# The input projection of an encoder layer: x loaded in runs of 32 tokens and transposed in squares of 32 by VectorE, with the rows of w_in permuted to match

## The diff under test

From the second block on, x is loaded so that partition 32a + k holds token k of each run of 32 and the a-th quarter (256) of its features; each piece moved is 1 KB, and four DMAs replace one. VectorE transposes eight times a block, 128 x 512 elements in squares of 32 x 32, in place of TensorE's 32 tiles. The features then lie on the partitions in another order, so the rows of w_in and the gain are permuted: the load of w_in becomes 32 DMAs of 32 rows, the gain is put together by 16 small copies on GpSimd. A token's squares now lie on four partitions: ScalarE makes 16 sums of 256 elements, and one small matmul with a 0/1 matrix (same_row, made by GpSimd) adds the four and hands them to all. The scale is a tensor_tensor with a broadcast operand in place of a tensor_scalar. The first block is still transposed by TensorE, from a copy x_rows that is written in the permuted order.

```diff
--- before.py
+++ after.py
@@ -55,6 +55,10 @@
 DveFeed = namedtuple("DveFeed", "make_t rest_of_a rest_of_w u_sums up_of_odd second_tile rest")
 SpFeed = namedtuple("SpFeed", "first_weights second_weights rest")
 PeFeed = namedtuple("PeFeed", "first_tile rest")
+
+
+SQUARE = 32
+ROWS = P // SQUARE
...
+        self.gain_rows = sb("gain_rows", [P, KT], F32, small + 800)
+        self.same_row = sb("same_row", [P, P], F32, small + K)
+        self.norm_blocks = [sb(f"{name}_blocks", [P, HALF // SQUARE], F32, small + K + 512 + 64 * i)
+                            for i, name in enumerate(("sumsq", "var", "std", "tmp", "rstd"))]
+        self.x_rows = sb("x_rows", [P, 4, D], F32, above + 16 * K)
+        self.x_turned = sb("x_turned", [P, 4, HALF], F32, self.folds_at)
         self.gain2_loaded = sem("gain2_loaded")
         self.w_out_raw = [sb(f"wout_raw{i}", [P, 2, 4, HALF], F32, above + 16 * K * i) for i in range(2)]
         self.pool_chain = sem("pool_chain")
@@ -324,6 +334,11 @@
     dve.wait_ge(chain, done + 4)
 
 
+def by_square(ap):
+
+    return ap.rearrange("p (c a i) -> p a c i", a=ROWS, i=SQUARE)
+
+
 def project_in(nc, ctx, ahead, mixer, pooled, x, w_in, g1, ident, z_scr, table, channel, w_fourier, edge):
 
 
@@ -339,12 +354,21 @@
     WIDE = HALF + PAD
     junk, eye, gain, warm = ahead.junk, ahead.eye1, ahead.gain1, ahead.warm
     sumsq, var, std, tmp, rstd = ahead.norm1
+    sumsq_blocks, var_blocks, std_blocks, tmp_blocks, rstd_blocks = ahead.norm_blocks
...
+    NBLK = HALF // SQUARE
+    RUN = D // ROWS
+    norm_bank = ahead.bank[7]
...
+    constants_made = sem("constants_made1")
+    GAIN_MADE = DMA + ROWS * ROWS
...
     def sync(sp):
         def load_x(j, slot):
-            sp.dma_start(xin[slot][:, :, :],
-                         x[bass.ds(j * HALF, HALF), :].rearrange("(t p) d -> p t d", p=P)).then_inc(x_loaded[slot], DMA)
+            rows = x[bass.ds(j * HALF, HALF), :].rearrange("(b k) (a e) -> a k b e", k=SQUARE, a=ROWS)
+            for a in range(ROWS):
+                sp.dma_start(xin[slot][a * SQUARE:(a + 1) * SQUARE, :, :].rearrange("p q (b e) -> p (q b) e", e=RUN),
+                             rows[a]).then_inc(x_loaded[slot], DMA)
 
         def store_z(j, c):
             sp.wait_ge(z_staged, j * KT + c + 1)
@@ -375,9 +405,10 @@
         for t in range(4):
             sp.dma_start(xin[0][:, t, :], x[t * P:(t + 1) * P, :]).then_inc(x_first[t], DMA)
         sp.dma_start(eye[:, :], ident).then_inc(const_loaded, DMA)
-        sp.dma_start(gain[:, :], g1).then_inc(const_loaded, DMA)
         for d in range(KT):
-            sp.dma_start(w_raw[:, d, :], w_in[d * P:(d + 1) * P, :]).then_inc(ahead.row_loaded[d], DMA)
+            for a in range(ROWS):
+                first = a * RUN + d * SQUARE
+                sp.dma_start(w_raw[a * SQUARE:(a + 1) * SQUARE, d, :], w_in[first:first + SQUARE, :]).then_inc(ahead.row_loaded[d], DMA)
         load_x(1, 1)
         sp.dma_start(edges[:, :], edge).then_inc(edge_loaded, DMA)
         with sp.Fori(0, NJ // 2 - 1) as it:
@@ -399,7 +430,22 @@
             store_z(NJ - 1, c)
 
     def gpsimd(pool):
+        for a in range(ROWS):
+            for m in range(ROWS):
+                pool.wait_ge(constants_made, DMA + a * ROWS + m)
+                pool.tensor_copy(gain[a * SQUARE:(a + 1) * SQUARE, :].rearrange("p (t m) -> p m t", m=ROWS)[:, m, :],
+                                 gain_rows[m * SQUARE:(m + 1) * SQUARE, 2 * a:2 * a + 2]).then_inc(constants_made, 1)
+        pool.wait_ge(constants_made, GAIN_MADE)
         pooled.begin(pool)
+        pool.wait_ge(const_loaded, DMA)
+        blocks = [slice(a * SQUARE, (a + 1) * SQUARE) for a in range(ROWS)]
+        pool.tensor_tensor(same_row[:, blocks[0]], eye[:, blocks[0]], eye[:, blocks[1]], ALU.add).then_inc(constants_made, 1)
+        for a in range(2, ROWS):
+            pool.wait_ge(constants_made, GAIN_MADE + a - 1)
+            pool.tensor_tensor(same_row[:, blocks[0]], same_row[:, blocks[0]], eye[:, blocks[a]], ALU.add).then_inc(constants_made, 1)
+        pool.wait_ge(constants_made, GAIN_MADE + ROWS - 1)
+        for a in range(1, ROWS):
+            pool.tensor_copy(same_row[:, blocks[a]], same_row[:, blocks[0]]).then_inc(constants_made, 1)
         pool.wait_ge(edge_loaded, DMA)
         for j in range(NJ):
             for g in range(4 if j < NJ - 1 else 3):
@@ -407,29 +453,35 @@
                 pooled.group(pool, j, g)
 
     def scalar(act):
-        def squares(j, n, slot):
-
-            first = isinstance(j, int) and j == 0
-            if not first:
-                act.wait_ge(x_loaded[slot], n * DMA)
+        def first_squares():
+
             for t in range(4):
-                if first:
-                    act.wait_ge(x_first[t], DMA)
+                act.wait_ge(x_first[t], DMA)
                 if t:
-                    act.wait_ge(squares_done, j * 4 + t)
-                act.activation(junk[:, :], xin[slot][:, t, :], ACT.Square,
-                               accum_out=sumsq[:, slot, t:t + 1]).then_inc(squares_done, 1)
-                if first and t % 2:
+                    act.wait_ge(squares_done, t)
+                act.activation(junk[:, :], xin[0][:, t, :], ACT.Square,
+                               accum_out=sumsq[:, 0, t:t + 1]).then_inc(squares_done, 1)
+                if t % 2:
                     act.wait_ge(var_ready, t // 2 + 1)
                     act.activation(std[:, 0, t - 1:t + 1], var[:, 0, t - 1:t + 1], ACT.Sqrt).then_inc(std_ready, 1)
-            if not first:
-                act.wait_ge(var_ready, j + 2)
-                act.activation(std[:, slot, :], var[:, slot, :], ACT.Sqrt).then_inc(std_ready, 1)
-
-        def round_h(j, slot, d):
+
+        def squares(j, loads, slot):
+
+            act.wait_ge(x_loaded[slot], loads)
+            for b in range(NBLK):
+                q, run = b // 4, slice(b % 4 * RUN, (b % 4 + 1) * RUN)
+                act.wait_ge(squares_done, 4 + (j - 1) * NBLK + max(b - 3, 0))
+                act.activation(junk[:, run], xin[slot][:, q, run], ACT.Square,
+                               accum_out=sumsq_blocks[:, b:b + 1]).then_inc(squares_done, 1)
+
+        def root(j):
+            act.wait_ge(var_ready, j + 2)
+            act.activation(std_blocks[:, :], var_blocks[:, :], ACT.Sqrt).then_inc(std_ready, 1)
+
+        def round_h(j, slot, d, first=False):
 
             act.wait_ge(transposed, j * KT + d + 1)
-            act.activation(h_hi[slot][:, d, :], t_ps[d % 4][:, :], ACT.Identity,
+            act.activation(h_hi[slot][:, d, :], (t_ps[d % 4] if first else x_turned[:, d % 4, :])[:, :], ACT.Identity,
                            scale=gain[:, d:d + 1]).then_inc(h_hi_done, 1)
 
         def stage_z(j, c, first=False):
@@ -450,10 +502,12 @@
             staged.then_inc(z_staged, 1)
 
         def step(j, n_next, slot, first=False):
-            squares(j + 1, n_next, 1 - slot)
+            squares(j + 1, n_next * ROWS * DMA + slot * DMA, 1 - slot)
             before = 5 if first else 3
             for c in range(before):
                 stage_z(j, c, first)
+                if c == before - 1:
+                    root(j + 1)
             for k in range(max(KT - before, 4)):
                 for d in range(2 * k, min(2 * k + 2, KT)):
                     round_h(j + 1, 1 - slot, d)
@@ -461,23 +515,24 @@
                     stage_z(j, before + k, first)
 
 
+        act.dma_start(gain_rows[:, :], g1).then_inc(constants_made, DMA)
         act.wait_ge(warm_ready, 1)
         act.activation(warm
...
-        squares(0, 0, 0)
+        first_squares()
         for d in range(KT):
-            act.wait_ge(ahead.row_loaded[d], DMA)
+            act.wait_ge(ahead.row_loaded[d], ROWS * DMA)
             act.activation(w_hi[:, d, :], w_raw[:, d, :], ACT.Copy).then_inc(w_hi_done, 1)
             if d == 0:
                 act.wait_ge(rstd_chain, 2 * 4)
                 for side, done in ((slice(0, HALF), left_scaled), (slice(HALF, D), xn_ready)):
-                    act.activation(xin[0][:, 2, side], xin[0][:, 2, side], ACT.Copy, scale=rstd[:, 0, 2:3]).then_inc(done, 1)
-                act.wait_ge(const_loaded, 2 * DMA)
-            round_h(0, 0, d)
+                    act.activation(by_square(x_rows[:, 2, side]), row_part(2, side), ACT.Copy, scale=rstd[:, 0, 2:3]).then_inc(done, 1)
+                act.wait_ge(constants_made, GAIN_MADE)
+            round_h(0, 0, d, first=True)
         step(0, 1, 0, first=True)

...
     def vector(dve):
-        def rows_norm(slot, tiles, count, squares, scaled=None):
+        def rows_norm(tiles, count, squares):
 
             dve.wait_ge(squares_done, squares)
-            dve.tensor_scalar(var[:, slot, tiles], sumsq[:, slot, tiles], 1.0 / D, EPS, ALU.mult, ALU.add).then_inc(var_ready, 1)
+            dve.tensor_scalar(var[:, 0, tiles], sumsq[:, 0, tiles], 1.0 / D, EPS, ALU.mult, ALU.add).then_inc(var_ready, 1)
             dve.wait_ge(std_ready, count + 1)
```

(111 more changed lines are left out.)

## What the kernel has to compute

```python
def rmsnorm(x, g):
    r = lax.rsqrt(jnp.mean(x * x, axis=-1, keepdims=True) + EPS)
    return x * r * g

def encoder_layer(x, norm1_g, w_in, w_fourier, w_pool, pool_scale, w_out, norm2_g, w_gate, w_up, w_down):
    h = rmsnorm(x, norm1_g)
    z = h @ w_in
    za, zb = halves of z           # 512 columns each
    ya = fourier_mix(za, w_fourier)
    yb = pool_mix(zb, w_pool, pool_scale)
    x = x + jnp.concatenate([ya, yb], axis=-1) @ w_out
    h = rmsnorm(x, norm2_g)
    return x + (jax.nn.silu(h @ w_gate) * (h @ w_up)) @ w_down
```

## Baseline

| | before |
|---|---|
| median of 3 runs | 2533.81 us (2533.08 to 2534.22) |
| profiled execution, its own time | 2533.81 us |
| its span in the profile | 2532.0 us |
| TensorE (PE) busy | 2517.0 us, 99% |
| VectorE (DVE) busy | 1640.9 us, 65% |
| ScalarE (ACT) busy | 941.3 us, 37% |
| GpSimd (POOL) busy | 141.6 us, 6% |
| share of the last chain on PE | 96% |

### Its profile

How to read it: one execution, slowest core, us unless ns; L and a number is a source line. 1 busy time by engine, 2 the same in 40 slices (tenths; PEclk the granted TensorE clock), 3 DMA queues, 4 the chain that set the end, 5 groups by cost and what they waited for, 6 DMA issues and landing times.

```text
span 2532.0 us, 32753 instructions
## 1 busy us (share of the span) xinstructions
PE 2517.0 (99%) x11493; PEld 2091.2 (83%) x11493; DVE 1640.9 (65%) x2608; ACT 941.3 (37%) x1672; POOL 141.6 (6%) x200
## 2 busy tenths in 40 slices
PE   9999999999999999999999999999999999999998
PEld 7888888888788888888888888888888888888887
DVE  4322588878976766777667687767764654555665
ACT  5333346666533333433333343333332322223333
POOL 2434600000000000000000000000000000000000
PEclk9999999999999999999999999999999999999999
DMA  4322345667522222522222253223236664454553
GB/s 192 117 79 112 144 177 187 238 241 277 207 96 108 108 95 108 208 96 108 108 95 108 108 193 110 108 90 113 108 137 245 224 225 150 140 183 148 191 199 149
DMA packets 134806, 381.62 MB, mean 151 GB/s; under 512 B 10049, under 2 KB 25665, under 8 KB 125505
## 3 DMA queue, kind: packets, MB, share of 16 engines
q1 hardware_dynamic: 126736, 350.61, 38.6%
q0 software_dynamic: 7984, 29.89, 3.1%
HBM read 253.85 MB, written 126.62 MB: 150 GB/s over the span
## 4 chain that ended last, share of the span: by engine, by line
PE 96%; DVE 1%; ACT 1%; DMA 1%; issue 1%; SPq 0%; DVEq 0%; ACTq 0%
PE bank L309 31%; PE bank L311 31%; PE bank L310 31%; PE bank L1075 1%; PE bank L550 1%; PE bank L1755 1%; ACT a_hi L2136 0%; DMA t_raw_pair<-in_w_down 0%; DVE a_lo L2327 0%; PE bank L1136 0%; DMA a_raw<-ha_scr 0%; DMA xin<-in_x 0%; DVE x L1560 0%; ACT h_out L1377 0%; ACT junk L420 0%
## 5 line engine op out<-in xcount | busy, mean ns | idle before, releaser
L309 PE MATMUL bank<-a_hi,w_hi 128*128 128x512 f32 x1848 | 719.6, 389 | 2.5 <-DVE w_lo L2338 1.9
L310 PE MATMUL bank<-a_lo,w_hi 128*128 128x512 f32 x1848 | 719.0, 389 | 0.0
L311 PE MATMUL bank<-a_hi,w_lo 128*128 128x512 f32 x1848 | 718.9, 389 | 0.0
L309 PEld LDWEIGHTS bank<-a_hi,w_hi 128*128 128x128 f32 x1848 | 346.9, 188 | 76.8 <-DVE w_lo L2338 3.1
L311 PEld LDWEIGHTS bank<-a_hi,w_lo 128*128 128x128 f32 x1848 | 346.9, 188 | 71.9
L310 PEld LDWEIGHTS bank<-a_lo,w_hi 128*128 128x128 f32 x1848 | 346.9, 188 | 71.7
L309 PE MATMUL bank<-t_hi,s_hi 128*128 128x512 f32 x924 | 359.4, 389 | 0.0
L310 PE MATMUL bank<-t_lo,s_hi 128*128 128x512 f32 x924 | 359.4, 389 | 0.0
L311 PE MATMUL bank<-t_hi,s_lo 128*128 128x512 f32 x924 | 359.4, 389 | 0.0
L2149 ACT ACTIVATE w_hi<-t_raw 128x512 fp32r<-128x512 f32 x256 | 162.2, 634 | 462.6 <-PE bank L311 387.2
L2488 DVE TENSOR_TENSOR s_lo<-s_raw,s_hi 128x512 fp32r<-128x512 f32 x231 | 156.2, 687 | 231.2 <-ACT s_hi L2224 231.1
(11 more groups left out here) (217 smaller groups left out, 3081.6 us busy)
## 6 DMA issues: line engine op xcount, KB each, us to landing
s_scr<-sums_out SPq DMA_DIRECT2D x33, 1792.0 KB, 5.9
s_raw<-s_scr SPq DMA_DIRECT2D x42, 1024.0 KB, 5.0
w_raw<-in_w_gate SPq DMA_DIRECT2D x64, 512.0 KB, 3.6
w_raw<-in_w_up SPq DMA_DIRECT2D x64, 512.0 KB, 4.4
wd_staged<-in_w_down SPq DMA_DIRECT2D x121, 256.0 KB
a_raw<-ha_scr SPq DMA_DIRECT2D x21, 1024.0 KB, 4.9
s_raw<-s_scr SPq DMA_DIRECT2D x21, 768.0 KB, 5.0
x<-in_x SPq DMA_DIRECT2D x24, 512.0 KB, 4.4
```

Source lines behind the costliest of these rows:

```text
L309: pe.matmul(out, w_hi, m_hi, start=first, stop=False, **checks)
L310: pe.matmul(out, w_hi, m_lo, start=False, stop=False, **checks)
L311: return pe.matmul(out, w_lo, m_hi, start=False, stop=last, **checks)
```

## Expected

TensorE was taken to bound the stage: 18.0 us of transposes leave, 1.5 us of row sums and 3 us of first-block wait return, a gain of 13.5 us. Forecast 2520.3 us, range 2514.5 to 2527 us.

## Measured

The kernel needs nearly the same time, 0.26% less.

| | before | after |
|---|---|---|
| median of 10 runs each | 2533.93 us (2533.08 to 2534.94) | 2527.09 us (2526.11 to 2529.15) |
| ratio, 95% interval | | 0.9974 (0.9964 to 0.9984) |
| profiled execution, its span | 2533.81, 2532.0 us | 2526.94, 2525.1 us |
| busy: PE, DVE, ACT, POOL | 2517.0, 1640.9, 941.3, 141.6 us | 2503.1, 1671.1, 951.1, 148.2 us |
| DMA packets | 134806 | 143108 |

The change made the kernel 6.8 us faster, about half of the 13.5 us that were forecast, and just outside the range.

The account below looks back on a forecast made before the run.

Parts of the forecast that it names:

- the transposes' time: Five blocks after the first: eight transposes cost TensorE 0.90 us, so 20 groups take 18.0 us off its path.
- The row sums: Five small matmuls on TensorE that add the squares: estimated 0.3 us each, 1.5 us coming back.
- VectorE's room: Later blocks: norm, eight transposes and eight rests take some 18 us of 27 left in a 43.5 us block.
- A square transpose of 128 x 512: VectorE, later blocks: each estimated at 0.7 us; at 3 us or more the time would be about 2543 us.
- a scale: VectorE, later blocks: each costs about 1.2 us, like the 1024-wide tensor_tensor.
- the loss in the first block: TensorE waits for a bank because ScalarE copies z near 39 us: 2 to 5 us, say 3.
- The landing of x: First block: block 1's x, in pieces of 1 KB, lands near 30 us.
- Its issue: First block: 32 weight loads take about 16 us to issue, so block 1's x is issued near 19 us, not 7.7.
- ScalarE's sums: First block: 16 short pieces of block 1's x summed in about 9 us, from 29.6 us at the earliest, before copying z.

## Afterwards

### Why the prediction was half right

**What was right: TensorE bounds the stage, and the transposes' time leaves the path.** The prediction took 0.90 us for each group of eight transposes, 18.0 us for the 20 groups of the five later blocks. With the transposes gone and the weights loaded in plain rows of 128 (a kernel that leaves the permutation of the rows out, so that z is another sum, but does the same work), the stage ended 16.8 us earlier, 18.0 less the 1.2 us of the new row sums, and the kernel took 2517.99 us against 2533.99. The kernel before, with every one of those transposes done twice, took 2553.11. The speed-up is that.

**The row sums** were put at 0.3 us each and cost 0.23.

**VectorE's room** was judged rightly. A square transpose of 128 x 512 was put at 0.7 us and shows 696 ns, a scale at 1.2 and shows 1270 ns; waiting for each row sum VectorE idles 12 to 23 us, and in the later blocks TensorE waits for nothing. The groups of VectorE after:

```profile
L570 DVE STREAM_TRANSPOSE x_turned<-xin 128x512 f32<-128x512 f32 x40 | 27.1, 696 | 0.6
L561 DVE TENSOR_TENSOR xin<-xin,rstd_blocks 128x1024 f32<-128x1024 f32 x20 | 24.2, 1270 | 0.2
```

The Trainium skill says ("VectorE: DVE Perf Modes", The three transpose paths) that VectorE's transpose works on squares of 32 x 32 and is no transpose of 128 x 128; no run here tried a larger square. It is why this change had to move the rows of w_in, and with them the load that failed below.

**What was wrong: the loss in the first block, forecast as 3 us, was 8.7 us.** The place was named rightly: ScalarE, in program order, sums block 1's x before it copies z, and TensorE needs the bank. Two terms were off. The landing of x was put near 30 us; it was 37.0. Its issue was forecast near 19 us and came at 18.5, so the time that 32 DMAs take to issue was right: the step that failed is the one from issue to landing, put at 11 us, which took 18.5. And no loss of clock was counted. ScalarE's sums were overestimated, 9 us where they took 6.4, which by luck hid a part of the first error: the copy came at 43.4 and not near 39, TensorE started its fifth column tile 7.0 us later than before (44.04 and 37.04), and ran the next 24 matmuls at a clock that was halved at first (0.58 of full from 44 to 48 us), for 1.7 us more. These 5.7 us beyond the forecast 3, and some 1.2 us of waits that came back behind the stage, less the 0.3 by which the row sums were cheaper, make 6.6 of the 6.7 us between the forecast gain of 13.5 and the 6.8 that were measured.

**Why x lands late.** Not from the pace of the issues: at 0.47 us for 128 KB they allow 279 GB/s, and the DMA engines were full all the time, at 240 GB/s for the weights and some 205 for x, in place of 419. The form of the load did it, 32 partitions at a time. The kernel before with its weights cut into 32 rows a DMA moved 244 GB/s with full engines; cut into as many DMAs of 128 partitions, in pieces of 1 KB, it left the engines a fifth idle at 280 GB/s and took 2533.49 us, as before. With the weights in plain rows of 128 in the changed kernel, everything else kept, x was in by 28 us, the wait and the half clock were gone, and the kernel took 9.1 us less than the change as it is (16.0 of gain against 6.8). That is the main cause of the shortfall. The plain load also has 8 DMAs in place of 32, and the changed kernel with 32 DMAs over 128 partitions was not run. An estimate says that the later issue alone would cost little: 2.1 MB of x at 205 GB/s, issued at 18.5 us, are in by 28.7, and ScalarE is free for its sums at 29.8 in the kernel with the plain load. The Trainium skill has the mechanism ("SBUF — State Buffer", Door 1: The DMA port swizzle): the speed of a DMA follows the number of SBUF's 16 ports that its partitions reach, and 32 neighbouring partitions reach 8. By it the rate halves to 8/16 of 419, an estimate of 210 GB/s; the traces show 240 to 245 for the weights and about 205 for x. Why the weights are above half was not tried.

**The wait was a matter of order too.** With the first copy of z placed after the fourth of the 16 sums, no load touched, the kernel took 2520.91 us, 12.7 us of gain: x still landed at 37.7, but the copy waited for four sums and not 16. The stage ended 4.2 us earlier than in the change as it is; the rest came from shorter waits behind it.

**What came behind the stage** was not in the prediction: 1.2 to 1.8 us of the gain are lost again, in the main in TensorE's waits after 300 us (3.7 us in the changed kernel, 4.4 with plain weights, 2.6 before; with the copy of z moved they were 2.1). What causes them wasn't tried.

### What to carry to other kernels

When work leaves the bounding engine, look at the load that the new layout needs, and price it by partitions reached and by the size of its outermost dimension, not by bytes or by issues: here DMAs of 128 KB over 32 partitions moved at 244 GB/s with full engines. The permuted rows loaded by 8 DMAs, whose source had an outermost dimension of 4, moved at 106 GB/s with the engines busy for a quarter, and the kernel took 2555.12 us. A late landing can be paid again as clock, here with 1.7 us. And an in-order engine that serves two masters should serve the bounding one first: moving one copy of z ahead of 12 short sums gave 5.9 us of the 9.1 that were lost, 4.2 of them in the stage.

### What the runs showed of the hardware

- Full DMA engines don't mean full speed: a share of 1.04 went with 244 GB/s over 32 partitions and 1.02 with 419 GB/s over 128.
- Pieces of 1 KB cost less than the 32 partitions did: over 128 partitions full engines moved 355 GB/s in pieces of 1 KB (12 to 16 us, share 1.04) and 420 in pieces of 4 KB; over 32 partitions some 205 in pieces of 1 KB and 240 to 245 in pieces of 4 KB.
- The granted clock fell behind TensorE's idleness of 4.0 us (0.58 of full from 44 to 48 us) and also of 2.1 us (0.57 from 40 to 44 us, with the copy of z moved), and stayed at 1.00 in the kernel with plain weights, whose TensorE had no wait there. Idleness of 2.0 us went both ways: the clock fell behind it at the start of the changed kernel (0.65 from 12 to 16 us) and stayed at 1.00 from 12 to 20 us in the kernel before with weights in 32 rows a DMA.
- Eight transposes of 128 x 128 float32 cost 0.87 us when eight others stand before them.
